# Six weight pieces converted memory to memory, and attention scores moved up in the order of work

## The diff under test

Light steps `wc` are added, 24 of them at positions 20.02, 22.62, ... of the order: each is a DMA of GpSimd's queue that converts one chunk of the pieces wb0, gm1, ga1, wb1, wout0 and wout1 from `w_all` straight into `wscr`. These pieces then have no first use through GpSimd's load and no store; SyncE loads them from `wscr` at the first use too, behind a wait for all four copies of the piece. In the order, each `as` step is moved up to directly behind the heavy group it followed, ahead of light steps in between, but not ahead of an `ap`, an `an` or another `as`.

```diff
+LATE = ("wb0", "gm1", "ga1", "wb1", "wout0", "wout1")
...
+    light += [(20 + 2.6 * k + 0.02, ("wc", PIDX[LATE[k // 4]], k % 4)) for k in range(4 * len(LATE))]
...
+    start = 0
+    for n, s in enumerate(raw):
+        if s[0] in ("fm", "tm", "gb", "go"):
+            start = n + 1
+        elif s[0] in ("ap", "an", "as"):
+            if s[0] == "as":
+                raw.insert(start, raw.pop(n))
+            start = start + 1 if s[0] == "as" else n + 1
...
-    first = {}
+    first = {(PIDX[n], c): None for n in LATE for c in range(4)}
...
+                if kind == "wc":
+                    g, c = s[1:]
+                    pool.dma_start(out=wscr[g, :, c * 1024:(c + 1) * 1024], in_=w_all[g, :, c * 1024:(c + 1) * 1024]) \
+                        .then_inc(*tick(f"c_d{g}", c, 16))
+                    continue
...
                     if q0 != q:
-                        W.wait_ge(*at(f"s_w{PLACE[q0]}", q0)); W.wait_ge(*at("p_acc", LAST_USE[x]))
+                        if q0 is None:
+                            W.wait_ge(*C.total(f"c_d{g}"))
+                        else:
+                            W.wait_ge(*at(f"s_w{PLACE[q0]}", q0))
+                        W.wait_ge(*at("p_acc", LAST_USE[x]))
```

More of the change, by code:

```diff
@@ L617, in tensor_program @@
                 kind = s[0]
-                if kind in ("wl", "el", "eb"):
+                if kind in ("wl", "el", "eb", "wc"):
                     continue
@@ L871, in scalar_program @@
                 kind = s[0]
-                if kind in ("wl", "el"):
+                if kind in ("wl", "el", "wc"):
                     continue
@@ L1597, in sync_program @@
                     continue
-                if kind == "eb":
+                if kind in ("eb", "wc"):
                     continue
```

## What the kernel has to compute

```python
h = rms_norm(x, norm_g)
z = h @ w_in + b_in                      # 1024 -> 6664 columns, split into
mq, mk, mv, mo, mz, mi, mf, aq, ak, av, az, gm, ga = split(z)
h_m = mlstm(conv(mq, mk), mv, mi, mf, mo)   # recurrent over blocks, state C, n, m
s = einsum("bqhd,bkhd->bhqk", q, k) * 64 ** -0.5 + bias   # band of 5 key tiles of 128
h_a = softmax(s) @ v
u_m = (h_m * silu(mz)) @ w_bm
u_a = (h_a * silu(az)) @ w_ba
y = x + (sigmoid(gm) * u_m + sigmoid(ga) * u_a) @ w_out
```

## The kernel as it stood

| | value |
|---|---|
| time, median of 3 runs | 1641.24 us (1640.54 to 1646.91) |
| the profiled execution's own time | 1637.98 us |
| its span, slowest core (core 4) | 1636.4 us; the 8 cores 1613.1 to 1636.4 |
| PE busy | 1340.9 us (82%) |
| DVE / ACT / POOL busy | 859.8 / 808.3 / 330.3 us |
| wscr<-sb_ring stores | 68, of 256.0 KB, median 6.9 us to landing |
| sb_ring<-w_all loads | 68, median 7.5 us |
| chain that ended last | PE 52%, DVE 12%, issue 11%, ACT 11%, DMA 9%; `wscr<-sb_ring` alone 6% |

### Its profile

How to read it: one execution, slowest core, us unless ns; L and a number is a source line. 1 busy time by engine, 2 the same in 40 slices (tenths; PEclk the granted TensorE clock), 3 DMA queues, 4 the chain that set the end, 5 groups by cost and what they waited for, 6 DMA issues and landing times.

```text
span 1636.4 us, 30181 instructions; the slowest of 8 cores (1613.1 to 1636.4 us)
## 1 busy us (share of the span) xinstructions
PE 1340.9 (82%) x8954; PEld 680.7 (42%) x8954; DVE 859.8 (53%) x1580; ACT 808.3 (49%) x1640; POOL 330.3 (20%) x519
## 2 busy tenths in 40 slices
PE   2757765698777899889998999899889988898967
PEld 1323233444333445434554444344544444344523
DVE  3364334363345754666457645764576466654422
ACT  1744343364243555556565545455556555465400
POOL 4211121113130112211221122112221121021211
PEclk9978787799888999999999999999999999999989
DMA  9983773238565455645656475536464555453475
GB/s 187 144 148 61 118 122 58 68 82 178 130 146 156 138 120 160 162 117 139 185 135 182 85 188 141 181 78 179 119 165 126 161 142 155 111 159 94 119 127 179
DMA packets 132304, 222.73 MB, mean 136 GB/s; under 512 B 26146, under 2 KB 30774, under 8 KB 132148
## 3 DMA queue, kind: packets, MB, share of 16 engines
q1 hardware_dynamic: 111036, 200.49, 47.5%
q0 software_dynamic: 19952, 20.20, 9.4%
q10 hardware_dynamic: 1160, 0.12, 0.1%
HBM read 200.78 MB, written 40.17 MB: 147 GB/s over the span
## 4 chain that ended last, share of the span: by engine, by line
PE 52%; DVE 12%; issue 11%; ACT 11%; DMA 9%; SPq 2%; POOL 1%; ACTq 1%; DVEq 1%; POOLq 0%
PE ps_pA L654 27%; DMA wscr<-sb_ring 6%; PE ps_pA L846 4%; DVE sb_CA L1220 4%; PE ps_pA L666 4%; PE ps_pA L859 3%; PE ps_pS L770 3%; DMA sb_ybuf<-x_p 2%; ACT sb_CA L951 1%; PE ps_pXA L786 1%; ACT sb_TH L996 1%; ACT sb_PT L1071 1%; PE ps_pA L644 1%; DVE sb_ybuf L1424 1%; DMA sb_relc<-relb_c 1%
## 5 line engine op out<-in xcount | busy, mean ns | idle before, releaser
L654 PE MATMUL ps_pA<-sb_hT,sb_ring 128*128 128x512 bf16 x2816 | 704.8, 398 | 14.8 <-ACT sb_QR L979 5.3
L654 PEld LDWEIGHTS ps_pA<-sb_hT,sb_ring 128*128 128x128 bf16 x2816 | 267.8, 101 | 320.6 <-issue 78.3
L1071 ACT ACTIVATE sb_PT<-ps_pS 128x512 bf16<-128x512 f32 x280 | 167.2, 597 | 136.3 <-PE ps_pS L770 135.3
L985 ACT ACTIVATE sb_thg<-ps_pA,sb_bfm_h 128x512 bf16<-128x512 f32 x128 | 88.3, 690 | 165.9 <-PE ps_pA L654 131.9
L770 PE MATMUL ps_pS<-sb_aqT,sb_KTr 128*128 128x128 bf16 x1120 | 110.3, 222 | 66.8 <-ACT sb_PT L1071 64.5
L1220 DVE SCALAR_TENSOR_TENSOR sb_CA<-sb_zr,sb_cw,sb_CA 128x512 f32<-128x512 bf16 x192 | 147.1, 766 | 19.1 <-ACT sb_mixT L937 4.9
L1417 DVE SCALAR_TENSOR_TENSOR sb_scr<-sb_thg,ps_pA 128x512 f32<-128x512 bf16 x128 | 87.3, 687 | 104.7 <-PE ps_pA L846 92.8
L1553 POOL TENSOR_TENSOR sb_mixT<-sb_scr 128x512 bf16<-128x512 f32 x64 | 86.5, 1351 | 274.5 <-DVE sb_scr L1417 251.7
L770 PEld LDWEIGHTS ps_pS<-sb_aqT,sb_KTr 128*128 128x128 bf16 x1120 | 78.9, 99 | 123.2 <-issue 91.6
L859 PE MATMUL ps_pA<-sb_ring,sb_mixT 128*128 128x512 bf16 x512 | 125.8, 392 | 2.7 <-POOL sb_mixT L1553 2.4
L666 PE MATMUL ps_pA<-sb_ring,sb_hT 128*128 128x512 bf16 x512 | 124.4, 387 | 0.1
(11 more groups left out here) (259 smaller groups left out, 1938.2 us busy)
## 6 DMA issues: line engine op xcount, KB each, us to landing
sb_ring<-wscr SPq DMA_DIRECT2D x476, 256.0 KB, 4.3
sb_ring<-w_all POOLq DMA_DIRECT2D x68, 256.0 KB, 7.5
wscr<-sb_ring SPq DMA_DIRECT2D x68, 256.0 KB, 6.9
sb_ybuf<-x_p SPq DMA_DIRECT2D x64, 256.0 KB, 5.0
y_p<-sb_ybuf SPq DMA_DIRECT2D x64, 256.0 KB, 2.6
sb_xin<-x_p SPq DMA_DIRECT2D x30, 512.0 KB, 6.1
v_p<-sb_stage SPq DMA_DIRECT2D x8, 256.0 KB, 2.3
k_p<-sb_stage SPq DMA_DIRECT2D x8, 256.0 KB, 3.3
```

The lines of the kernel that those rows point to most:

```text
L654: i = pe.matmul(pA[b][:, 0:NT], lhsT=wv[:, kc, :], rhs=hTv[p][:, kc, 0:NT], start=(kc == 0), stop=(kc == 7))
L985: act.activation(out=thgv[sm][:, toff, 0:NT], in_=pb[:, 0:NT], func=AF.Tanh, bias=bfm_h[:, ch:ch + 1], scale=0.5).then_inc(*tick("a_thg", ...
L1071: act.activation(out=PT[:, nb * 512:(nb + 1) * 512], in_=pS[:, :], func=AF.Exp, scale=0.125) \
```

## Measured

Faster: a run takes 0.76% less time than it did.

The changed kernel took 1630.01 us (median of 4 runs, 1628.31 to 1632.94) against 1641.91 us of the kernel before in the same measurement: ratio 0.9924, 95% interval 0.9897 to 0.9951. That is faster by about 12 us, inside the forecast range and under half of the 27 us forecast. Executions in which the cores of one die ran at a lower granted clock than the others are left out of every ratio in this document. The profiled execution spans 1631.3 us on its slowest core, now core 3 (cores 1601.4 to 1631.3).

A forecast was written before the change was run, and what follows sets the result against it. Between 82 and 573 us the kernel was taken as bound less by TensorE than by the weights' first passage (f32 load, bf16 store, ring place). Sum: 1641 - 19 (stores) - 8 (scores) = 1614 us, range 1592 to 1640.

The forecast's parts named there:

- Stores of the last six pieces: Chain of waits, 403.81 to 454 us: taking 24 of 68 stores out and making 24 f32 loads bf16 gains 19 us.
- the 38 us: From 410 to 533 us: the most that can be lost, from TensorE's busy time times clock; half was taken as gain.
- the waits that would keep part of the 38 us: State outputs, the convolution chain and the reload at 509 us keep part of the at most 38 us; none sized.
- The copies at no cost: Copies run earlier, about 100 to 400 us, where DMA share is 0.26 to 0.87; the sum has no term for them.
- the rival: Copies delay the first f32 loads' passage 2 us each, 48 us against 27 gained: 1662 us; slower given 0.10.
- Scores moved up, 8 us: From 370 us on: of TensorE's 56.3 us wait for the exponential freeing the score bank, some 8 us come back.
- the rise of other waits: With score matmuls moved ahead of light work, waits such as that for the mLSTM output (21.5 us) may grow.

## Review

### Why the prediction was right in its direction and wrong in its size

The forecast was 1641 - 19 - 8 = 1614 us; the measured gain was 12 us (ratio 0.9924), and 7 us when measured again (0.9958). Of its three steps one held and two failed.

- **Stores of the last six pieces, 19 us: right, in part by luck.** The forecast read from the chain of waits that TensorE stood behind these stores from 404 to 454 us, and took half of the 38 us that the stretch loses. With the copies left out as well, and the last six pieces replaced by those of other pieces that lie in scratch anyway (so the results differ, the work does not), the kernel ran 21.7 us faster than before (ratio 0.9868, 0.9846 to 0.9890). The stretch from the fourth ga1 group of tile 0 to the first ga0 group of tile 1 fell from 46.4 us to 28.3 us in that kernel and to 28.1 us in the changed one. The half was a guess: the forecast named the waits that would keep part of the 38 us and sized none of them. And the 21.7 us are those of the whole route, with the scores moved: 24 stores gone, and 24 f32 loads of GpSimd's queue turned into bf16 loads of SyncE's. No run parts the two.
- **The copies at no cost: wrong, and the larger of the two steps that failed.** The sum had no term for them. Sharing of the DMA engines with the stores already waited for was named as the rival, at 2 us for each of the 24 copies or 48 us, but the sum took nothing of it; beside the copies stood only the DMA share of the windows, 0.26 to 0.87. The copies cost 9 to 15 us: 0.9868 without them against 0.9924 and 0.9958 with them. Some 5 to 8 us of it fall at one place (38.1 and 40.2 us from the second ak to the first az group of tile 0, against 32.7 without copies), and 4 us at the first ga1 groups. At 168 to 192 us the chain already hung on one store to scratch, and with two copies under way beside it that store took 22.96 us instead of 16.18. GpSimd's ring load waited for it, and with it the mLSTM steps behind that load and then TensorE, 16.5 us instead of 6.6 (all on core 4), and 12.9 instead of 9.4 as a mean of the 8 cores. The mean share hid this: from 168 to 186 us the two main DMA queues filled 96% of the 16 engines' time before a copy was added. Added to the kernel before, with everything else as it was, the same copies made it 17.7 us slower.
- **Scores moved up, 8 us: wrong.** The forecast took part of TensorE's wait for the exponential as gain. Moved alone, they gave a ratio to the kernel before of 1.0028 (0.9991 to 1.0065); with the copies kept and the move undone, the ratio was 0.9923, against 0.9924 and 0.9958 with the move. From 580 to 1600 us, as means of the 8 cores with the scores alone moved, the wait for the exponential did fall by 11.4 us, but the wait for the mLSTM output rose by 4.2 us and that for attention by 1.6 us. The 5.5 us of waiting that were really saved came back as busy time: TensorE was granted 1.2 GHz for 77.2 us instead of 60.6 and was busy 5.1 us longer. The forecast had named the rise of other waits as a danger and still booked the gain; it had no step for the clock.

So the main cause of the measured 12 us is the removal of 24 stores, with their f32 loads, from the chain in tile 1's passage, worth some 22 us, of which the copies that make it possible gave back 9 to 15.

Open: which share of the 22 us belongs to the stores and which to the loads. Whether the copies and the stores meet in the DMA engines or at the memory behind them; no run tells the two apart. Whether moving the scores costs a few us: from the first az to the third gm0 group of tile 0 the kernels with the move took 121.5 to 126.0 us and those without it 116.5 to 123.0, which overlap. Why the granted clock is lower with the scores moved. Whether a later place for the copies (the first of them issued at 218.4 us instead of 143.7 on core 4; ratio to before 0.9889, 0.9844 to 0.9934) beats the change as made.

### What to carry to other kernels

When work is moved to a stretch with spare DMA share, price it by what the chain of waits holds there, not by the mean share: two copies added beside one awaited store of 256 KB went with 6.8 us more for that store, in a window with a mean DMA share of 0.73, of which the 18 us that mattered were 96% full. Ask where the moved transfer will be in flight, and what is being waited for at that moment. A wait that an engine shows is a gain only if the next producer in line is ready earlier too; here, moving one small step up in an order that all engines share renamed half of the wait, and longer matmuls at a lower granted clock took the rest. So compare busy time and granted clock along with the waits, and over all cores: core 4 alone told only the first half.

### What the runs showed of the hardware

- With copies on the software queue in flight, transfers of the hardware queue took longer: a store of 256 KB 22.96 us instead of 16.18 (core 4), stores issued from 163 to 176 us a median of 22.5 us instead of 16.3 (8 cores, four kernels with copies there and four without), and from 370 to 440 us on core 4, against the kernel without copies, chunk loads a median of 5.9 us instead of 4.0 and x loads 9.4 us instead of 5.7.
- The granted TensorE clock rose with the work: with the stores gone, the window from 410 to 451 us had 0.92 instead of 0.83, and that from 451 to 492 us 0.96 instead of 0.83, where a window's figure is the mean of stretches at 2.4 GHz (1.00) and at 1.2 GHz (0.50). TensorE had been busy 29.27 and 29.88 of 41 us there, and was busy 31.59 and 37.45.
- Fewer waits do not always mean a higher clock: with the scores moved, TensorE's waits from 580 to 1600 us fell from 108.9 to 103.4 us, and its time at 1.2 GHz rose from 60.6 to 77.2 us (means of 8 cores).
- The passage of tile 0 isn't the same each time: from the second ak to the first az group of tile 0 the changed kernel took 38.1 and 40.2 us, and its ratio to before was 0.9924 and 0.9958.
